# In-place low halves and an adding transfer in the last two products of an encoder layer

**Profiler page.** The page is one execution under the profiler, slowest core; times in us unless marked ns, Lnnn a source line. Parts: engine busy times, 40 slices in busy tenths (PEclk is TensorE's granted clock), DMA queues, the critical chain, the costliest instruction groups (busy, mean ns, idle before and its releaser), DMA issues.

```text
span 1633.4 us, 21587 instructions
## 1 busy us (share of the span) xinstructions
PE 1625.9 (100%) x7512; PEld 1355.5 (83%) x7512; DVE 1347.7 (83%) x1678; ACT 975.6 (60%) x1378; POOL 29.1 (2%) x27
## 2 busy tenths in 40 slices
PE   9999999999999999999999999999999999999998
PEld 8888888888888888888888888888888888888887
DVE  6778877778787877868787789989899978989898
ACT  6654555556665665656666656656566756566564
POOL 1010000000000000000000000000000000000000
PEclk9999999999999999999999999999999999999999
DMA  8666665646556554756555567767666675857664
GB/s 305 214 191 182 205 207 167 206 135 220 167 162 193 171 201 147 220 162 187 173 154 180 175 199 239 257 206 246 206 233 205 208 252 172 271 193 240 223 215 159
DMA packets 134382, 328.52 MB, mean 201 GB/s; under 512 B 10656, under 2 KB 15264, under 8 KB 134304
## 3 DMA queue, kind: packets, MB, share of 16 engines
q1 hardware_dynamic: 133168, 326.93, 62.9%
q10 hardware_dynamic: 1136, 0.57, 0.1%
HBM read 319.08 MB, written 8.39 MB: 200 GB/s over the span
## 4 chain that ended last, share of the span: by engine, by line
PE 98%; DVE 1%; ACT 1%; DMA 0%; issue 0%; SPq 0%
PE bank L2317 13%; PE bank L2320 13%; PE bank L2319 13%; PE bank L2212 12%; PE bank L2215 12%; PE bank L2214 12%; PE bank L2009 3%; PE bank L2011 3%; PE bank L2010 3%; PE bank L2083 2%; PE bank L2084 2%; PE bank L2085 2%; PE bank L2064 1%; PE bank L2146 1%; PE bank L2049 1%; PE bank L2048 1%
## 5 line engine op out<-in xcount | busy, mean ns | idle before, releaser
L2317 PE MATMUL bank<-w_lo,aT_hi 128*128 128x512 f32 x668 | 260.7, 390 | 0.3 <-DVE arena L1589 0.3
L2320 PE MATMUL bank<-w_hi,aT_lo 128*128 128x512 f32 x668 | 260.0, 389 | 0.0
L2319 PE MATMUL bank<-w_hi,aT_hi 128*128 128x512 f32 x668 | 259.9, 389 | 0.0
L2212 PE MATMUL bank<-w_lo,aT_hi 128*128 128x512 f32 x588 | 231.1, 393 | 0.0
L2215 PE MATMUL bank<-w_hi,aT_lo 128*128 128x512 f32 x588 | 229.3, 390 | 0.0
L2214 PE MATMUL bank<-w_hi,aT_hi 128*128 128x512 f32 x588 | 229.0, 389 | 0.0
L907 ACT ACTIVATE w_hi<-raw 128x1024 fp32r<-128x1024 f32 (+1 forms) x126 | 132.6, 1057 | 149.9 <-PE bank L2320 133.8
L1377 DVE TENSOR_TENSOR w_lo<-raw,w_hi 128x1024 fp32r<-128x1024 f32 x119 | 145.4, 1222 | 86.8 <-ACT w_hi L786 86.8
L1690 DVE TENSOR_TENSOR w_lo<-raw,w_hi 128x1024 fp32r<-128x1024 f32 (+1 forms) x126 | 152.5, 1216 | 37.9 <-ACT w_hi L907 37.7
L786 ACT ACTIVATE w_hi<-raw 128x1024 fp32r<-128x1024 f32 x119 | 125.5, 1055 | 68.2 <-PE bank L2215 65.3
L2317 PEld LDWEIGHTS bank<-w_lo,aT_hi 128*128 128x128 f32 x668 | 125.4, 188 | 27.0 <-DVE w_lo L1690 0.8
(11 more groups left out here) (428 smaller groups left out, 3402.5 us busy)
## 6 DMA issues: line engine op xcount, KB each, us to landing
raw<-in_w_in_dram SPq DMA_DIRECT2D x262, 512.0 KB, 3.8
raw<-in_w_out_dram SPq DMA_DIRECT2D x100, 512.0 KB, 4.3
raw<-in_w_gate_dram SPq DMA_DIRECT2D x90, 512.0 KB, 5.0
stage<-in_w_in_dram SPq DMA_DIRECT2D x56, 512.0 KB, 3.7
stage<-in_w_gate_dram SPq DMA_DIRECT2D x38, 512.0 KB, 4.8
stage<-in_w_out_dram SPq DMA_DIRECT2D x28, 512.0 KB, 5.0
out_dram<-arena SPq DMA_DIRECT2D x7, 1024.0 KB, 5.6
arena<-in_x_dram SPq DMA_DIRECT2D x4, 1024.0 KB, 7.2
```

Of the source, the lines that this page charges most:

```text
L2212: nc.tensor.matmul(ps, ahi, wlo, start=touched[k] == 0, stop=False)
L2317: nc.tensor.matmul(ps, ahi, wlo, start=touched[k] == 0, stop=False)
L2319: nc.tensor.matmul(ps, ahi, whi, start=False, stop=False)
L2320: return nc.tensor.matmul(ps, alo, whi, start=False, stop=touched[k] == total[k])
```

**Starting point.**

| | before |
|---|---|
| median of 3 runs | 1634.01 us |
| the profiled execution's own time | 1635.22 us |
| its span | 1633.4 us |
| TensorE (PE) busy | 1625.9 us (100%) |
| VectorE (DVE) busy | 1347.7 us (83%) |
| ScalarE (ACT) busy | 975.6 us (60%) |
| GpSimd (POOL) busy | 29.1 us (2%) |
| weight loads raw<-in_w_gate_dram, from issue to landing | 5.0 us (median of 90) |
| chain that ended last | PE 98%, DVE 1%, ACT 1% |

**Task.**

```python
h = rms_norm(x, norm_g[0])
u = h @ w_in                                  # 4096 x (4096 + 1024 + 1024 + 4096): q, k, v, z
q, k, v, z = jnp.split(u, [Q_W, Q_W + KV_W, Q_W + 2 * KV_W], axis=-1)
# q and k normalised by head; banded attention (|t - s| <= 128), ALiBi slopes and a sink per head -> o
x = x + (o * jax.nn.silu(z)) @ w_out          # 4096 x 4096, stage OUT of the kernel
gate = jax.nn.sigmoid(rms_norm(x, ple_norm_g[0]) @ w_gate)   # 4096 x 4096, stage GATE
x = x + (p[0] @ w_proj) * gate
```

**Change tried.** The low half of a weight unit is written over the raw unit that it comes from, so a set is held until TensorE has used it; there are five such sets for loads, a sixth (SUMS) that only block sums use, and four sets of high halves, and the plan gives a set to each quad and to each quad's sums. A seven-product quad works with other sums: its first, the two left blocks of one row added, is made in SBUF by an adding transfer of GpSimd's queue that reads the block once more from the weights and adds it to the landed neighbour; VectorE makes the three others in two instructions. The products are regrouped over the four units (P5 moves from the third to the first, P7 from the fourth to the third), and the signs of three evacuation sums turn. Lines left out are of the plan's bookkeeping, of waits that name the new sets, and of the same replacement of slots by sets.

```diff
+        free = list(low_free)
+        if free[STAGE] is None or q.pair == 0 and (STAGE, q.stage) not in used:
+            free[STAGE] = (stage_from, stage_from)
+        if free[SUMS] is None or q.pair == 0 and (SUMS, q.stage) not in used:
+            free[SUMS] = (sums_from, sums_from)
+        if kind:
+            k = min(range(6), key=lambda k: (free[k][1], k != SUMS))
+            q.sums, q.sums_free = k, low_free[k][1] if low_free[k] else 0
+            q.sums_first = (k, q.stage) not in used
+            q.sums_opens = (k, q.stage, q.pair) not in used
+            used |= {(k, q.stage), (k, q.stage, q.pair)}
+            low_free[k] = (q.unit + 3, q.unit + 4)
         else:
-            q.slots = (4, 5) if q.pos in (1, QUADS - 1) else (0, 1)
-        q.slot_free = tuple(slot_free[s] for s in q.slots)
...
+            k = min(range(5), key=lambda k: free[k][1])
+            q.low, q.low_free = k, low_free[k] or (0, 0)
+            q.low_first = (k, q.stage) not in used
+            used |= {(k, q.stage), (k, q.stage, q.pair)}
+            low_free[k] = (q.unit + 1, q.unit + 2)
+            low_count[k] += 1
+            q.low_count = 16 * low_count[k]
+            added_count[k] += q.strassen
+            q.added_count = 16 * added_count[k]
     return table, loads
...
@@ -301,7 +344,10 @@
         stage4 = stage[:, :].rearrange("q (c h n) -> q c h n", c=8, h=2)
         nextT = stage[:, :].rearrange("q (j t) -> q j t", t=SEQ)
         nextT4 = stage[:, :].rearrange("q (c a t) -> q c a t", a=4, t=SEQ)
-        raw = sb("raw", [P, RING, 2 * N])
+        with ExitStack() as under:
+            weights = under.enter_context(nc.sbuf_tensor("weights", [P, 3, RING, 2 * N], F32))
+        raw, low_raw = weights[:, 0, :, :], weights[:, 2, :, :]
+        raw_lo = sb("raw_lo", [P, RING, 2 * N], F32R)
         w_hi = sb("w_hi", [P, RING, 2 * N], F32R)
         w_lo = sb("w_lo", [P, RING, 2 * N], F32R)
...
@@ -392,8 +438,30 @@
             low = 6144 if moved else 5120
             return stage[:, low:low + 2048].rearrange("q (h n) -> q h n", h=2)
 
-        def raw_set(k):
-            return raw[:, k:k + 2, :] if k < RING else stage[:, 6144:8192].rearrange("q (h n) -> q h n", h=2)
+        low_src = [raw[:, 0:2, :], raw[:, 2:4, :], low_raw[:, 0:2, :], low_raw[:, 2:4, :],
+                   stage[:, 6144:8192].rearrange("q (h n) -> q h n", h=2),
+                   at(5376, 2048).rearrange("q (h n) -> q h n", h=2)]
+        low_dst = [raw_lo[:, 0:2, :], raw_lo[:, 2:4, :], w_lo[:, 0:2, :], w_lo[:, 2:4, :], ext_stage[:, :, :],
+                   arena_mid[:, 0:2048].rearrange("q (h n) -> q h n", h=2)]
+        top_of = [[w_hi[:, 0, :], w_hi[:, 1, :]], [w_hi[:, 2, :], w_hi[:, 3, :]], [slot_hi[4], slot_lo[4]],
+                  [slot_hi[5], slot_lo[5]]]
+
+        def low_of(q, h):
+            return (q.low, h) if h < 2 else (q.sums, h - 2)
+
+        def unit_src(q, h):
+            k, u = low_of(q, h)
+            return low_src[k][:, u, :]
+
+        def unit_lo(q, h):
+            k, u = low_of(q, h)
+            return low_dst[k][:, u, :]
+
+        def unit_hi(q, h):
+            return top_of[q.top][h] if h < 2 else top_of[q.sums_top][h - 2]
+
+        def sums_of(q):
+            return low_src[q.sums].rearrange("q h (b n) -> q (h b) n", n=N)
 
         ident = sb("ident", [P, P])
...
@@ -574,19 +646,22 @@
             def load_quad(q):
 
                 w = w_out if q.stage == OUT else w_gate
-                if q.pair == 0 and q.raw == RING:
+                if q.low == STAGE and q.low_first:
                     sp.wait_ge(conv_lo, QUADS * (q.stage + 1))
                 for h in range(2):
-                    sp.wait_ge(lo_done, q.raw_free[h])
+                    if q.low in (RAW_A, RAW_B) and q.stage == OUT and q.low_first:
+                        sp.wait_ge(lo_done, U_OUT - RING + 2 * q.low + h + 1)
+                    else:
+                        sp.wait_ge(pe_half, q.low_free[h])
                     (j, b), (j2, b2) = q.parts(h)
-                    dst = raw_set(q.raw)[:, h, :]
+                    dst = low_src[q.low][:, h, :]
                     if j == j2:
                         src = w[j * P:(j + 1) * P, q.pair * 2 * N:(q.pair + 1) * 2 * N]
                     else:
                         col = (2 * q.pair + b) * N
                         src = w[j * P:(j + 2) * P, col:col + N].rearrange("(a q) n -> q a n", q=P)
                         dst = dst.rearrange("q (a n) -> q a n", a=2)
-                    sp.dma_start(dst, src).then_inc(raw_in[q.raw + h], 16)
+                    sp.dma_start(dst, src).then_inc(landed[q.low][h], 16)
 
             def load_x_pair(m):
 
...
@@ -698,8 +772,22 @@
             with pool.Fori(0, N_KV - 1) as c:
                 group(c)
             group(N_KV - 1)
-            pool.wait_ge(mean_ready, 2)
-            pool.tensor_tensor(r[:, :], ssr[:, :], mhalf[:, 0:TOK], ALU.pow).then_inc(r_ready, 1)
+
+            def add_left(q):
+
+                w = w_out if q.stage == OUT else w_gate
+                j = 2 * q.i
+                pool.wait_ge(landed[q.low][0], q.low_count)
+                pool.dma_start(low_src[q.low][:, 0, N:2 * N], w[j * P:(j + 1) * P, q.pair * 2 * N:q.pair * 2 * N + N],
+                               accum_op=ALU.add).then_inc(added[q.low], 16)
+
+            for s in (OUT, GATE):
+                if s == GATE:
+                    pool.wait_ge(mean_ready, 2)
+                    pool.tensor_tensor(r[:, :], ssr[:, :], mhalf[:, 0:TOK], ALU.pow).then_inc(r_ready, 1)
+                for q in loads:
+                    if q.stage == s and q.strassen:
+                        add_left(q)
 
 
         @block.scalar
...
@@ -894,17 +982,19 @@
 
             def hi_unit(q, h):
 
-                if h < 2:
-                    act.wait_ge(raw_in[q.raw + h], q.raw_count)
-                    src = raw_set(q.raw)[:, h, 0:N] if q.strassen and h == 0 else raw_set(q.raw)[:, h, :]
+                if q.strassen and h == 0:
+                    act.wait_ge(added[q.low], q.added_count)
+                elif h < 2:
+                    act.wait_ge(landed[q.low][h], q.low_count)
                 else:
-                    act.wait_ge(t_done, 3 * q.nth + h)
-                    src = T[:, 2 * (h - 2):2 * (h - 2) + 2, :].rearrange("q k n -> q (k n)")
-                act.wait_ge(pe_half, q.slot_free[h])
-                if (q.stage, q.pair, q.pos) == (GATE, 0, 9) and h >= 2:
-                    act.wait_ge(proj_ps, h - 1)
-                dst = slot_hi[q.slots[h]]
-                nc.scalar.activation(dst[:, 0:N] if q.strassen and h == 0 else dst, src, ACT.Copy).then_inc(hi_done, 1)
+                    act.wait_ge(t_done, 2 * q.nth + 2)
+                act.wait_ge(pe_half, q.top_free[h] if h < 2 else q.sums_top_free[h - 2])
+                if q.top_first and h < 2:
+                    act.wait_ge(proj_ps, q.top - TOP_Q + 1)
+                elif q.sums_top_first and h >= 2:
+                    act.wait_ge(proj_ps, q.sums_top - TOP_Q + 1)
+                cols = slice(0, N if h == 3 else 2 * N)
+                nc.scalar.activation(unit_hi(q, h)[:, cols], unit_src(q, h)[:, cols], ACT.Copy).then_inc(hi_done, 1)
 
             def ext_hi_part(s, chunks, count):
 
...
@@ -1680,35 +1770,33 @@
             def lo_unit(q, h):
 
                 dve.wait_ge(hi_done, ends(q, h))
-                dst, top = slot_lo[q.slots[h]], slot_hi[q.slots[h]].bitcast(F32)
                 if q.strassen and h == 0:
-                    dst, top, src = dst[:, 0:N], top[:, 0:N], raw_set(q.raw)[:, 0, 0:N]
-                elif h < 2:
-                    src = raw_set(q.raw)[:, h, :]
-                else:
-                    src = T[:, 2 * (h - 2):2 * (h - 2) + 2, :].rearrange("q k n -> q (k n)")
-                nc.vector.tensor_tensor(dst, src, top, ALU.subtract).then_inc(lo_done, 1)
+                    dve.wait_ge(t_done, 2 * q.nth + 2)
+                cols = slice(0, N if h == 3 else 2 * N)
+                nc.vector.tensor_tensor(unit_lo(q, h)[:, cols], unit_src(q, h)[:, cols],
+                                        unit_hi(q, h)[:, cols].bitcast(F32), ALU.subtract).then_inc(lo_done, 1)
 
             def weight_sums_1(q):
 
-                for h in range(2):
-                    dve.wait_ge(raw_in[q.raw + h], q.raw_count)
-                dve.wait_ge(lo_done, q.sums_free)
-                if q.pair == 0 and q.i == strassen_from(q.stage, 0):
+                dve.wait_ge(added[q.low], q.added_count)
+                dve.wait_ge(landed[q.low][1], q.low_count)
+                if q.sums_free:
+                    dve.wait_ge(pe_half, q.sums_free)
+                if q.sums == SUMS and q.sums_first:
                     dve.wait_ge(ext_done, 3 * q.stage + 3)
-                elif q.stage == GATE and q.i == strassen_from(GATE, q.pair):
+                elif q.sums == SUMS and q.stage == GATE and q.sums_opens:
```

(135 more changed lines are left out.)

**Outcome.** Run time stayed within half a per cent, up by 0.13%.

The changed kernel takes 1636.38 us (median of 20 runs, 1635.86 to 1638.48) against 1634.41 us for the kernel before beside it (20 runs, 1633.35 to 1636.54): a ratio of 1.0013 with a 95% interval of 1.0007 to 1.0019. It is about 2 us slower, which is less than 0.2%. Its profiled execution took 1637.07 us, with a span of 1635.3 us.

The account below looks back on a forecast made before the run. TensorE, busy 692.72 of 693 us, was taken to bound the two changed stages. 1634.0 us plus 0.6 (P5's stall) plus 0.5 (starts of pairs) gave about 1635; the forecast was 1635.0 us, range 1632.5 to 1648.

Parts of the forecast that it names:

- TensorE bounds both stages: From about 930 us to the end, TensorE is busy 692.72 of 693 us, so no time can be saved there.
- VectorE's savings: Sums of 50 quads: about 0.69 us less each, some 34 us in all, buying slack and no time.
- P5, moved to the first unit: Last pair of GATE, after the second projection: P5 waits for its bank to be copied out, about 0.6 us lost.
- The term for the starts of pairs: Adding transfer ahead of a quad's first unit, sets held until TensorE used them: perhaps 0.5 us lost at starts of pairs.
- TensorE does not wait for VectorE: Both changed stages: VectorE is busy 615 of 693 us and TensorE does not wait for it, so its savings buy slack.
- The rival: Late adding transfers hold up ScalarE; TensorE waits some 0.3 us in most of 50 quads: about 1650 us; slower by over 0.2%: 0.35.
- five of them against three should cover that: Sets held until TensorE has used them: five sets against three should cover it, with perhaps 0.5 us lost at pair starts.

**Why the prediction came out right, and which terms were wrong.**

The prediction was 1635.0 us, within 0.2% of before; measured were 1636.38 against 1634.41 us, and its range of 1632.5 to 1648 held the time; that range was wide upwards for the sake of a rival. It forecast a loss of 1.1 us and 2.0 were measured. The main cause of the 2 us is the regrouping of the products in five of the 50 seven-product quads: the last quad of each pair of OUT, and the first seven-product quad of the last pair of GATE. With the old grouping put back in those five alone, and everything else of the change kept, the stretch from about 950 us to the last matmul fell from 679.93 to 677.97 us, against 677.96 before the change. A step below is the time from one matmul's start to the next, 0.227 us as a rule.

- That TensorE bounds both stages, and that VectorE's savings (34 us forecast, 33.7 measured) would buy no time, was right: with the old grouping back in the five quads VectorE is still 33 us less busy than before, and the stretch takes as long as before.
- That P5, moved to the first unit, would wait about 0.6 us for the copy of the second projection in the last pair of GATE was right in place and mechanism. The matmul starts show 0.76 us (a step of 0.88 us and one of 0.33 after it), and putting the old grouping back in that one quad shortened the stretch by 0.74 us. The estimate left out that the start after a late one comes a tenth late as well (a step of 0.33 us instead of 0.23).
- The term for the starts of pairs was mis-sized and had the wrong reason. The prediction allowed perhaps 0.5 us there for adding transfers and later release of sets, which were not what cost time there; that a term stood at the right place was luck. It is 1.18 us, four times 0.29. The last quad's second unit now closes its banks one product (0.68 us) later, VectorE's evacuation waits for that unit, and the low half of the new pair that stands behind the evacuation in VectorE's order is late by what no gap takes up. The old grouping in those four quads alone shortened the stretch by 1.13 us.
- What hid this is the statement that TensorE does not wait for VectorE. It rested on 692.72 busy of 693 us, and the view of waits seems to bear it out, with one wait of 0.3 us in both stages. The starts of the matmuls say otherwise: at each of those four places the step was 0.33 us instead of 0.23 before the change already, inside a matmul drawn as 0.50 us long. There was no slack there, for all the 78 us that VectorE is idle in the two stages. The Trainium skill, page "Perfetto Trace Analysis" (opening note), says that for judging how close a kernel is to roofline matmul busy time is a bad metric, because matmuls are pipelined. For short waits this trace agrees, with 0.1 us of waiting at each of these places inside a busy share of 100%.
- The rival, that adding transfers land late and cost 0.3 us in most of the 50 quads (1650 us), did not come true. They take long, 7.0 us from issue to landing in the median where a load twice the size took 5.0 before, but with all 50 left out the stretch was 679.95 us against 679.93.
- Two small shifts that the prediction did not have cancel. Where VectorE makes the sums for the first seven-product quad of OUT, TensorE loses 0.3 us: VectorE's first sum waits 3.43 us for TensorE to be done with a set. At 1617 us a step of 0.37 us for a low half has gone, 0.28 us in all. Both are also so with the old grouping in all 50 quads and without the adding transfers, so neither of these causes them. The first speaks against "five of them against three should cover that", by which the prediction put the holding of sets at little; that it is the later release is read from the wait and was not tried.

**What to carry to other kernels.**

When products are regrouped, a unit's end is a signal as well as a unit of work: list what waits for each unit (evacuations, copies, releases) and shift each by the products that moved ahead of it, above all in the last quad of an accumulation and the first of the next. Whether an in-order engine has slack is read where its wait ends last, not from its idle time in the stage: compare the steps from one matmul's start to the next, and take a matmul that needs a fresh half and starts 0.1 us late, with no wait listed, as a place with no slack. A grouping need not be the same in all quads: here the new one cost time in five only, and the old one in all 50 quads, with low halves in place, brought new waits of about 1.0 us at three other places.

**What the runs showed of the hardware that was not expected.**

- A transfer of 256 KB that adds into SBUF through GpSimd's queue took 7.0 us in the median from issue to landing, for the 21 from w_gate into the weight sets, beside plain loads of 512 KB of 5.1 us in the same kernel (with the old grouping in all 50 quads these 21 took 5.7 us); GpSimd itself was busy for 0.86 us for each. By the fit in the Trainium skill, page "DMA: Bandwidth & Descriptors", section "Anatomy of one DMA — SWDGE (gpsimd) path" (2.0 us and bytes over 436e3), the estimate for 256 KB would be 2.6 us; the measurement decides, and no run here separates the addition from the sharing of the DMA engines, which were busy for 0.76 of the stretch.
- After a late start, the next matmul also starts late: the step after a waiting matmul was 0.31 to 0.34 us and not 0.227, in the two stages of every kernel here, so each wait of TensorE cost about 0.1 us beyond itself. A step of 0.31 us also follows the first matmul after each run of transpositions, five times in each kernel from 930 us on, and that matmul had not waited: it starts 0.03 us after the last transposition.
- The part ahead of the stretch, the same work in all these kernels, took from 947.9 to 949.7 us from the first matmul on in the profiled executions. The spread is nearly as much as the whole effect of the change, which is why the comparison needed the stretch behind it.
